# Attention values of a first mixer: stationary shared values, probabilities scaled first, result written transposed

### Which function is being tuned?

```python
def attn_gmlp_mixer(h, hc, w_in, w_out, sink, w_s, b_s, row, col, need_ctx_out):
    q, k, v, ua, va = split_proj(h @ w_in)          # 512, 128, 128, 512, 512 columns
    q, k = axial_rope(q, row, col), axial_rope(k, row, col)
    kc, vc = jnp.split(hc @ w_in[:, Q_W:Q_W + 2 * KV_W], 2, axis=-1)
    attn = window_attention(q, k, v, kc, vc, sink)  # softmax over window, context and sink
    mix = chunk_gmlp(ua, va, w_s, b_s)
    return jnp.concatenate([attn, mix], axis=-1) @ w_out
...
        p = sink_softmax(jnp.concatenate([s_loc, s_ctx], axis=-1), sink)
        o = (jnp.einsum('bhgqk,bkhd->bqhgd', p[..., :span], vn.astype(jnp.float32))
             + jnp.einsum('bhgqk,bkhd->bqhgd', p[..., span:], v_ctx.astype(jnp.float32)))
```

### Which lines change?

VectorE now divides the exponentials by the row sum before the transposes (`weights1`). The four heads of a round have their transposed blocks gathered in a `pT` of twice the size, and one call of `values1` per round multiplies: 64 columns of a shared value head are stationary, and two heads' probabilities, 256 columns, move; the two value heads write to separate halves of the partitions. Its result is already transposed, so ScalarE copies it into `hT` (`heads_out`), and of `mixcat` only the gMLP half is transposed. The first four blocks of rows of the output weights are put in the order of head pairs on the host. Modulation rows 4 and 5 move from behind `in_tiles(5)` into the first round. VectorE's second half of the work on a round comes ahead of the scores of the next; in the last round it stays behind `gmlp_sums`.

```diff
--- before.py
+++ after.py
@@ -62,7 +62,7 @@
 
 
 NORMS = ["n1_0", "nctx", "n2_0", "n1_1", "n2_1", "nf1", "nmix", "nffn", "nf2"]
-TURNS = ["t1_0", "tctx", "tcat", "t2_0", "t2_1", "tmix", "tzy", "tffn"]
+TURNS = ["t1_0", "tctx", "t2_0", "t2_1", "tmix", "tzy", "tffn"]
 
 
 NORM_ORDER = [(name, t) for name in NORMS[:5] for t in range(NT)]
@@ -310,7 +310,7 @@
         modc = Carve(m1.at)(2, D)
         kvc = m1(NT, 256)
         kT = m1(512)
-        pT = m1(2, 4, P)
+        pT = m1(4, 2, 2, P)
         tmp1 = m1(NT * 320)
         gst = m1(5, NT * 8)
         asts = [m1(6, 4) for _ in range(2)]
@@ -618,7 +618,7 @@
             load_weights("out1", 2)
             load_weights("wq0", 1)
             load_weights("row_last", 1)
-            sp.wait_ge(S["turned"], turned("tcat", 4))
+            sp.wait_ge(S["cat_turned"], NT)
             for i in range(2):
                 sp.dma_start(lone[i], mod_row(16 + i)).then_inc(S[f"lone_landed{i}"], 16)
             load_weights("wq0_more", 2)
@@ -834,9 +834,16 @@
 
                 for k in heads:
                     act_.wait_ge(S["a_pt"], k + 1)
-                    if k >= 2:
-                        act_.wait_ge(S["a_pv"], k - 1)
-                    act_.activation(flat(pT[:, k % 2]), bank[4 + k % 2][:, :], ACT.Copy).then_inc(S["a_pt_ev"], 1)
+                    if k >= 4:
+                        act_.wait_ge(S["a_pv"], k // 4)
+                    act_.activation(pT[:, :, k % 2, k % 4 // 2], bank[4 + k % 2][:, :].rearrange("p (k t) -> p k t", k=4),
+                                    ACT.Copy).then_inc(S["a_pt_ev"], 1)
+
+            def heads_out(t):
+
+                act_.wait_ge(S["a_pv"], 2 * t + 2)
+                act_.activation(hT[:, 0:4, P * t:P * t + P], bank[6][:, :].rearrange("p (k t) -> p k t", k=4),
+                                ACT.Copy).then_inc(S["heads_ev"], 1)
 
             exps1(0)
             in_out(4)
@@ -846,19 +853,24 @@
             turned1_out(4, 5, 6, 7)
             exps1(2)
             in_out(6, 7)
+            heads_out(0)
             turned1_out(8, 9)
             act_.wait_ge(S["pin1_ev"], 8)
             for t in range(NT):
                 act_.activation(proj[:, t, 768:1792], proj[:, t, 768:1792], ACT.Gelu_apprx_tanh).then_inc(S["gelu1"], 1)
             turned1_out(10, 11)
             exps1(3)
-            turned1_out(12, 13, 14, 15)
             act_.wait_ge(S["gmlp_v"], 1)
             act_.activation(gst[:, 2], gst[:, 1], ACT.Sqrt).then_inc(S["g_rt"], 1)
+            turned1_out(12, 13, 14, 15)
+            heads_out(1)
             for r in range(8):
                 act_.wait_ge(S["mod"], 8 + r + 1)
                 act_.activation(flat(mod)[:, 2048 + 512 * r:2560 + 512 * r], bank[r % 4][:, :], ACT.Copy).then_inc(S["mod_ev"], 1)
-            transposes_out("tcat")
+            for t in range(NT):
+                act_.wait_ge(S["cat_turned"], t + 1)
+                act_.activation(hT[:, 4:8, P * t:P * t + P], bank[t][:, :].rearrange("p (k t) -> p k t", k=4),
+                                ACT.Copy).then_inc(S["cat_ev"], 1)
 
             def peer(l):
 
@@ -1383,34 +1395,29 @@
                 v.tensor_tensor(less, sink, top, ALU.subtract)
                 v.tensor_scalar(ast[:, 2], ast[:, 0], -1.0, None, ALU.mult).then_inc(S["a_negm"], 1)
 
-            def out1(it):
-
-                t = it // 2
-                ast = asts[it % 2]
+            def weights1(it):
+
+                sc1, ast = scs[it % 2], asts[it % 2]
                 v.wait_ge(S["a_exp"], 5 * it + 5)
                 link(v.tensor_tensor(ast[:, 4], ast[:, 4], ast[:, 3], ALU.add))
                 link(v.reciprocal(ast[:, 5], ast[:, 4]))
-                v.wait_ge(S["a_pv"], 4 * it + 4)
-                heads = mixcat[:, t, 0:512].rearrange("p (j a d) -> p a j d", j=2, a=4)
-                v.tensor_tensor(heads[:, 2 * (it % 2):2 * (it % 2) + 2],
-                                bank[6][:, 256 * (it % 2):256 * (it % 2) + 256].rearrange("p (a j d) -> p a j d", a=2, j=2),
-                                bc(by_pair_out(ast[:, 5]), 3, 64), ALU.mult).then_inc(S["attn_o"], 1)
+                for p in range(4):
+                    v.tensor_scalar(sc1[:, p], sc1[:, p], ast[:, 5, p:p + 1], None, ALU.mult).then_inc(S["a_p"], 1)
 
             softmax1(0)
+            weights1(0)
             softmax1(1)
-            out1(0)
+            weights1(1)
             softmax1(2)
-            out1(1)
             v.wait_ge(S["in_mbias"], 32)
             v.wait_ge(S["modp"], 12)
             v.tensor_tensor(mrows, bank[7][:, :], mbias, ALU.add).then_inc(S["rows_made"], 1)
+            weights1(2)
             softmax1(3)
             gmlp_sums()
-            out1(2)
+            weights1(3)
             gmlp_scaled()
-            out1(3)
             gmlp_out()
-            v.wait_ge(S["attn_o"], 4)
             v.wait_ge(S["mod_ev"], 16)
             gain_into(mod[:, 4], "norm2_0").then_inc(S["gain_used"], 1)
             v.wait_ge(S["gain_used"], 2)
@@ -2033,7 +2040,8 @@
 
             def project_out1(t, c):
 
-                pe.wait_ge(S["turned_ev"], turned("tcat", 2 * t + 2))
+                pe.wait_ge(S["heads_ev"], t + 1)
+                pe.wait_ge(S["cat_ev"], t + 1)
                 i = wat["out1"] + c
                 wait_weight(pe, i)
                 accumulate(bank[(4, 2)[t] + c][:, :], [(tile(hT[:, q], t), slot(i)[:, q]) for q in range(KT)]).then_inc(
@@ -2199,30 +2207,30 @@
             def turn1(k):
 
                 it, p = k // 4, k % 4
-                pe.wait_ge(S["a_exp"], 5 * it + p + 1)
+                pe.wait_ge(S["a_p"], k + 1)
                 if k >= 2:
                     pe.wait_ge(S["a_pt_ev"], k - 1)
                 for b in range(4):
                     ins = pe.transpose(tile(bank[4 + k % 2], b), tile(scs[it % 2][:, p], b), ident)
                 ins.then_inc(S["a_pt"], 1)
 
-            def value1(k):
-
-                it, p = k // 4, k % 4
-                j = head_of(it, p)[1]
-                pe.wait_ge(S["a_pt_ev"], k + 1)
-                if it:
-                    pe.wait_ge(S["attn_o"], it)
-                vals = [proj[:, b, 640 + 64 * j:704 + 64 * j] for b in range(NT)]
-                vals += [kvc[:, b, 128 + 64 * j:192 + 64 * j] for b in range(NT)]
-                at = 256 * (it % 2) + 64 * p
-                accumulate(bank[6][:, at:at + 64], [(pT[:, k % 2, b], vals[b]) for b in range(4)]).then_inc(S["a_pv"], 1)
+            def values1(it):
+
+                pe.wait_ge(S["a_pt_ev"], 4 * it + 4)
+                if it >= 2:
+                    pe.wait_ge(S["heads_ev"], 1)
+                for b in range(4):
+                    for j in range(2):
+                        val = proj[:, b, 640 + 64 * j:704 + 64 * j] if b < NT else kvc[:, b - NT, 128 + 64 * j:192 + 64 * j]
+                        ins = pe.matmul(bank[6][64 * j:64 * j + 64, 256 * (it % 2):256 * (it % 2) + 256], val, pT[:, b, j],
+                                        start=b == 0, stop=b == 3, skip_group_check=True)
+                ins.then_inc(S["a_pv"], 1)
 
             pe.wait_ge(S["operands_ev"], operand("tk1", 1))
             scores1(0, 0, 1, 2, 3)
             in_tiles(4)
             row_parts(2, 3)
-            between = {(1, 1): 6, (1, 3): 7, (2, 1): 10, (2, 3): 11, (3, 1): 13, (3, 3): 14}
+            between = {(0, 1): 4, (0, 3): 5, (1, 1): 6, (1, 3): 7, (2, 1): 10, (2, 3): 11, (3, 1): 13, (3, 3): 14}
             for it in range(4):
                 if it < 3:
                     scores1(it + 1, 0, 1, 2)
@@ -2232,12 +2240,11 @@
                 for p in range(4):
                     if p < 3:
                         turn1(4 * it + p + 1)
-                    value1(4 * it + p)
                     if (it, p) in between:
                         row_parts(between[it, p])
+                values1(it)
                 if it == 0:
                     in_tiles(5)
-                    row_parts(4, 5)
                 elif it == 1:
                     in_tiles(6)
                     row_parts(8)
@@ -2258,8 +2265,10 @@
                 pe.matmul(bank[r % 4][:, :], rows_of(r), mrows, start=True, stop=True).then_inc(S["mod"], 1)
             pe.wait_ge(S["mod_ev"], 16)
             pe.wait_ge(S["mixed"], NT)
-            transposes("tcat", mixcat, "attn_o", per=2)
-            pe.wait_ge(S["attn_o"], 4)
+            for t in range(NT):
+                for q in range(4):
+                    ins = pe.transpose(tile(bank[t], q), tile(mixcat[:, t], 4 + q), ident)
+                ins.then_inc(S["cat_turned"], 1)
             project_out1(0, 0)
             project_out1(0, 1)
             project_out1(1, 0)
@@ -2819,7 +2828,8 @@
 
         return np.ascontiguousarray(m.reshape(2, 4, 64, -1).transpose(1, 0, 2, 3)).reshape(512, -1)
 
-    whole = {"w_proj_nsa_2": by_pair_of_heads(f["w_proj_nsa_2"][0]), "mod_w_0": f["mod_w"][0], "mod_w_1": f["mod_w"][1], "peer_w_q_0": f["peer_w_q"][0], "peer_w_q_1": f["peer_w_q"][1],
```

(2 more changed lines are left out.)

### What did one profiled run look like?

One profiled execution on the slowest core, in us unless ns is written; L12 is line 12 of the kernel. 1 busy time (PEld: TensorE's weight loads), 2 busy tenths in 40 slices (PEclk: granted clock), 3 DMA queues, 4 the chain that ended last, 5 costly groups with the idle time before them and its releaser, 6 DMA issues.

```text
span 2378.7 us, 21456 instructions
## 1 busy us (share of the span) xinstructions
PE 2065.7 (87%) x7589; PEld 981.3 (41%) x7589; DVE 1157.2 (49%) x2844; ACT 654.3 (28%) x1825; POOL 600.5 (25%) x516
## 2 busy tenths in 40 slices
PE   7999999777787778999777777779989999999998
PEld 2455655332333235555222232234445544444443
DVE  2333766766676555776676666554534311111111
ACT  2232333323332322333332332332442210010001
POOL 0001344444444441334444444430000000000000
PEclk8999999999999999999999999999998999999999
DMA  8486999999999996999999999996312489999996
GB/s 360 194 376 284 376 420 416 419 419 421 414 407 419 412 420 260 388 420 420 418 421 421 419 407 421 407 394 263 152 72 115 177 369 428 427 428 427 426 427 265
DMA packets 98909, 864.05 MB, mean 363 GB/s; under 512 B 11352, under 2 KB 11480, under 8 KB 13552
## 3 DMA queue, kind: packets, MB, share of 16 engines
q0 software_dynamic: 73728, 536.90, 54.8%
q1 hardware_dynamic: 25072, 325.75, 32.9%
HBM read 861.56 MB, written 1.05 MB: 363 GB/s over the span
## 4 chain that ended last, share of the span: by engine, by line
PE 55%; DMA 27%; DVE 8%; ACT 4%; issue 3%; POOL 2%; SPq 0%; POOLq 0%; DVEq 0%; ACTq 0%
DMA arena<-in_experts,arena 19%; PE bank L2007 16%; PE bank L2354 15%; PE bank L2693 9%; DMA ring<-in_experts,arena 6%; PE bank L2739 4%; DVE arena L1487 3%; PE bank L2703 2%; ACT arena L929 2%; POOL arena L706 1%; PE bank L2130 1%; DMA arena<-in_w_up 1%; PE bank L2636 1%; DMA ring<-in_mod_w 1%; ACT arena L924 1%
## 5 line engine op out<-in xcount | busy, mean ns | idle before, releaser
L2354 PE MATMUL bank<-arena 128*128 128x512 f32 x1040 | 497.9, 624 | 136.0 <-ACT arena L929 136.0
L2354 PE MATMUL bank<-ring,arena 128*128 128x512 f32 x1008 | 467.3, 608 | 109.4 <-ACT arena L929 109.2
L706 POOL DMA_INDIRECT arena<-in_experts,arena x260 | 300.3, 1155 | 681.3 <-PE bank L2354 356.2
L1487 DVE SCALAR_TENSOR_TENSOR arena<-arena,h 128x1024 f32<-128x1024 f32 x260 | 318.6, 1226 | 234.6 <-DMA arena<-in_experts,arena 233.6
L1487 DVE SCALAR_TENSOR_TENSOR ring<-ring,h 128x1024 f32<-128x1024 f32 x252 | 308.9, 1226 | 218.1 <-DMA ring<-in_experts,arena 217.3
L706 POOL DMA_INDIRECT ring<-in_experts,arena x252 | 300.0, 1190 | 309.9 <-PE bank L2354 269.2
L2354 PEld LDWEIGHTS bank<-arena 128*128 128x128 f32 x1040 | 194.9, 197 | 417.5 <-ACT arena L929 210.1
L2354 PEld LDWEIGHTS bank<-ring,arena 128*128 128x128 f32 x1008 | 183.9, 191 | 374.8 <-ACT arena L929 188.1
L920 ACT ACTIVATE arena<-arena 128x2 f32<-128x2 f32 x256 | 52.1, 203 | 845.1 <-DVE arena L1487 458.4
L2007 PE MATMUL bank<-ring,hT 128*128 128x512 f32 (+2 forms) x544 | 226.0, 572 | 9.5 <-DVE arena L1741 4.8
L2693 PE MATMUL bank<-ring,arena 128*64 128x512 f32 x768 | 223.4, 592 | 1.7 <-ACT arena L1120 1.2
(11 more groups left out here) (430 smaller groups left out, 1753.0 us busy)
## 6 DMA issues: line engine op xcount, KB each, us to landing
ring<-in_w_gate SPq DMA_DIRECT2D x32, 2048.0 KB, 17.8
ring<-in_mod_w SPq DMA_DIRECT2D x20, 2048.0 KB, 12.1
arena<-in_w_up SPq DMA_DIRECT2D x16, 2048.0 KB, 20.7
arena<-in_w_down SPq DMA_DIRECT2D x16, 2048.0 KB, 15.8
ring<-in_w_up SPq DMA_DIRECT2D x16, 2048.0 KB, 16.2
ring<-in_w_down SPq DMA_DIRECT2D x16, 2048.0 KB, 11.5
ring<-in_w_in SPq DMA_DIRECT2D x9, 2048.0 KB, 7.6
ring<-in_peer_w_q SPq DMA_DIRECT2D x8, 2048.0 KB, 11.3
```

What stands on the lines that cost most here:

```text
L706: pool.indirect_dma_start(out=gslot(l, n), out_offset=None, in_=a["experts"], in_offset=bass.IndirectOffsetOnAxis(ap=idx_all[:, t, at:at + ...
L1487: ins = v.scalar_tensor_tensor(out=row, in0=row, scalar=1.0, in1=h[:, t], op0=ALU.mult, op1=ALU.mult, accum_out=act[:, t, HEAD * hh + k:HE ...
L2354: ins = pe.matmul(bank[2 * t + c][:, :], diag[:, PER * (j % 2) + k], row[:, 512 * c:512 * c + 512], start=j % (GROUPS // NT) == 0 and k == ...
```

### How fast was the old version?

| | before |
|---|---|
| median of three runs | 2385.34 us |
| profiled execution, its own time | 2380.49 us |
| its span | 2378.7 us |
| TensorE busy in the span | 2065.7 us (87%) |
| TensorE busy, 118 to 168 us | all of it |
| granted clock, 98 to 213 us | 1.00 |
| DMA share, 137 to 154 us | 1.01 (429 GB/s) |
| DMA share, 190 to 213 us | 0.56 (230 GB/s) |

### What was predicted before the run?

TensorE's work was taken to set the pace, with the weight stream as second limit. The terms 6.4 + 1.0 - 2.5 = 4.9 us of gain gave a forecast of 2380.5 us, between 2375 and 2386 us.

### What happened to the run time?

Change in run time: +0.48%.

The changed kernel takes 2392.38 us (median of nine runs, 2389.56 to 2399.68) against 2380.28 us for the kernel before on the same chips: ratio 1.0048, 95% interval 1.0037 to 1.0060, so about 11.4 us slower. Each ratio in this document is formed from all runs of both kernels, so it need not equal that of the medians, which lie 12.1 us apart here. Its profiled execution took 2392.38 us, with a span of 2390.5 us (2378.7 before).

A forecast was written before the change was run, and what follows sets the result against it.

The forecast's parts named there:

- The step that failed: Moved rows 4 and 5: their weights can follow, since the DMA share is only 0.51 from 118 to 131 us.
- The value products: Attention rounds: 16 instructions in two overlapping column groups take 1.9 us; 1.6 us off a round, 6.4 us in all.
- The scaling wait: Last round: TensorE's transposes wait for the scaling behind the gMLP sums on VectorE, giving back 2.5 us.
- the transposes before the output product: Ahead of the output product: eight of sixteen transposes go, taking off another 1.0 us.
- second limit: The weight stream, running beside TensorE's work at a DMA share of 1.01 from 137 us on.
- The strongest way to slower: Attention rounds: column groups do not overlap, 3.7 us a round; last round waits; near 2389 us; chance of slower 0.05.

### Why was the prediction wrong?

I forecast a gain of 4.9 us and a time of 2380.5 us, between 2375 and 2386 us. The kernel came out about 11.4 us slower (2392.38 against 2380.28 us, ratio 1.0048). The forecast time was counted from 2385.34 us, the median of three runs of the kernel before; the median of nine is 2380.28 us. That 2380.5 us is nearly the time of the kernel before is chance.

"The stage" below is the time from the start of the fifth tile of the input product to the start of the output product, 90.2 us in the kernel before and 99.9 us in the changed one.

**The main cause is where the change put the products of two modulation rows, 4 and 5.** They were moved from behind the input product into the first attention round. With those two products put back and the rest of the change kept, the kernel takes 2382.63 us against 2381.51 us (ratio 1.0000, interval 0.9990 to 1.0009). With them moved in the kernel before and nothing else, it is 1.0034 times as slow as before (1.0019 to 1.0049).

**How it costs.** Row 4 is loaded into the slot that row 2 frees, row 5 into that of row 3. The products of rows 2 and 3 run from 108.5 to 112 us in the changed kernel, and row 4 can run at 117.9 us and row 5 only at 123.9 us. TensorE waits for both while the input product, whose weights lie ready, stands behind them. That product frees the slot of row 6, and loads go out in one order: row 7's slot is free, but its load stands behind row 6's. So the DMA engines move nothing from 131 to 137 us, the next load goes out at 136.5 us, and rows 6 and 7 wait too, until 143.8 and 148.7 us. With the same two rows left in the round and only the input product put ahead of it, no row waits, and the kernel takes 2380.65 against 2381.51 us (ratio 0.9994).

**The step that failed** is the claim that the weights of the moved rows can follow, as the DMA share was only 0.51 between 118 and 131 us and the rows now free their slots there. A low share was read as room. It was a queue with nothing to issue: each load waited for a product. Moving the user of a load earlier doesn't move the load, which hangs on the slot's previous user. The profile before had the numbers: rows 2 and 3 done at 111.8 us, and two loads of 2.1 MB at the 429 GB/s of the busy stretch need 9.8 us more, so an estimate of about 122 us for row 5, at a place that TensorE would reach near 119 us (the transposes ahead of row 4 end at 116.6 us, then row 4's 1.9 and a transpose's 0.6). In the changed kernel rows 4 to 7 waited 1.22, 3.56, 2.78 and 2.39 us.

**The product order made it dearer.** The move alone lengthened the stage by 4.6 us, the rest of the change alone by 0.7 us, both together by 9.7 us. With the old value products, single heads' products filled the time in which row 5 was on its way. The new ones stand behind row 5 in one piece; the input product, and with it the next slot, comes 3.8 us later after the start of the stage than with the move alone. This is read from the timelines; no run separates it further.

**The value products** were forecast right: 1.9 us a round, measured 1.9 to 2.0 us, where the old ones took 3.5 us. Two halves of the array do overlap: 256 columns over the full array take 0.23 us an instruction and here 1.95 / 16 = 0.12 us, and in the trace the instructions for the two halves start in pairs, 7 ns apart, with about 0.22 us from pair to pair. The Trainium skill, TensorEngine Tiling (Array Packing), section "Theoretical Speedup", gives a speedup of up to 2 where one dimension is at most 64; the trace agrees (0.12 against 0.23 us).

**The scaling wait** in the last round was put at 2.5 us and measured 2.24 us (2.12 us with rows 4 and 5 put back). That the size fits is luck. I took TensorE to come to this round 4.8 us earlier and the gMLP sums to end 3.3 us earlier. With the rows put back and times counted from the start of the stage, TensorE is there 1.0 us earlier (66.1 against 67.1 us) and the sums end no earlier (67.4 against 67.3 us). I also left out what can follow: with the rows put back, the row product after that wait takes 3.41 us instead of 1.92 us, in a window with a granted clock of 0.57.

**Where the expected gain went.** The forecast took 6.4 us off for the value products and 1.0 us for the transposes before the output product, and gave 2.5 us back. With rows 4 and 5 put back, the stage is 0.7 us longer than before. Of the 7.4 us, the wait for the scaling takes 2.1 us, the low clock behind it 1.5 us, a wait for the weights of row 7 1.8 us, waits for ScalarE's copies ahead of transposes and value products 1.6 us (0.25 us before), and the transposes fall short by 0.5 us; somewhat under 1 us stays open. The copies had no term in my sum.

The stream stands behind that. With the rows put back and the last round's scaling left out too, the stage did not get shorter (91.9 us), as rows 13 and 14 then waited for weights: row 14, the last in the stage, started 73.7 us after its start, against 75.0 us in the kernel before. With half of the row loads' bytes that variant's row 14 started at 68.5 us and its stage fell to 85.0 us, while the kernel before, with half of the bytes, kept its 90.2 us. So before, TensorE's work set the stage, but the stream ended at nearly the same time: in this order of products it let row 14 start only 1.3 us earlier, and what was taken from TensorE beyond that became a wait. I had named the stream as second limit and then given it no term.

**The end of the stage.** Eight transposes less were to bring 1.0 us. They bring 0.5 us (from the first transpose to the output product 191.32 - 189.44 = 1.88 us before, 201.24 - 199.85 = 1.39 us after). The last value products, now behind the last modulation row, add 1.9 us. So from the start of row 14 to the output product it takes 15.1 us before and 16.5 us after.

**The strongest way to slower** that I named, column groups without overlap, was not the one that came. Late weights stood in it only as a small addition.

### What carries over to other kernels?

Before moving a product that reads a streamed slot, ask who frees the slot that it is loaded into, and who frees the slot behind it in the queue: it can't run before the first plus the transfer, and it must not stand ahead of the second. A low DMA share is room only if loads are waiting to be issued. Where engine and stream end a stage together, a saving on one must come with a saving on the other; halving the bytes of the loads, before and after the saving, shows which of them sets the stage.

### What did the hardware show that I had not expected?

Waits of TensorE of 2 to 4 us can cost more than their length, and the same wait does not do so each time. Windows of the kernel after around its wait of 3.56 us for the weights of row 5 (stretch, busy us of PE, PEld, DVE, ACT and POOL, granted clock, DMA share, GB/s):

```profile
119.00:124.00 5.00, 1.44 (x16) 0.49 (x12) 0.26 (x3) 3.50 (x10) 0.00 (x0) 1.00 0.55 233
124.00:129.00 5.00, 5.00 (x32) 1.86 (x32) 1.96 (x6) 0.00 (x0) 0.00 (x0) 0.66 0.00 0
```

And of the kernel with rows 4 and 5 put back, around its wait of 2.12 us in the last round:

```profile
162.00:168.00 6.00, 3.49 (x30) 1.54 (x27) 5.72 (x14) 5.05 (x13) 0.00 (x0) 1.00 1.01 431
168.00:172.00 4.00, 4.00 (x22) 0.95 (x21) 0.95 (x2) 0.70 (x2) 0.00 (x0) 0.57 1.00 426
```

After a stretch with TensorE busy for 1.44 of 5 us the granted clock falls to a mean of 0.66, a mixture of its two levels of 1.2 and 2.4 GHz. The row product then takes 2.62 instead of 1.92 us and the value products 2.89 instead of 1.95 us: 1.6 us on top of the wait. In the second kernel 3.49 busy of 6 us were followed by 0.57. The Trainium skill, TensorE: Matmul & The Clock Gate, Part 1, has the half rate as the default that activity releases; these rows agree: the clock fell behind sparse stretches, and it was at 1.00 again from 129.5 to 136 us under work without a gap.

But in the changed kernel 3.42 busy of 6 us (176 to 182 us), with a wait of 2.24 us at the same place, were followed by a granted clock of 1.00 and a row product of 1.92 us. And the wait of 2.14 us ahead of the stage's first product, which is in every kernel here, was followed by 8.75 us for this product with the input product put ahead, and by 7.1 us in all others. So one spell at the low clock costs 1 to 2 us, as much as a part of this change gains; what decides whether it comes is not shown.
